# One cast and one store for each weight piece, and another order of turns, in a two-layer decoder trunk on eight cores

### Which function is being tuned?

```python
def swiglu(x, w_gate, w_up, w_down):            # D_FF = 2816
    return (jax.nn.silu(x @ w_gate) * (x @ w_up)) @ w_down

for layer in range(2):
    f = swiglu(rms_norm(h, g_in), ffn_w_gate[layer, 0], ffn_w_up[layer, 0], ffn_w_down[layer, 0])
    h = h + 0.5 * rms_norm(f, g_out)
    hn = rms_norm(h, norm_mix[layer, 0])
    if layer == 0:   # conv of width 4, two block-diagonal gates, h_t = a_t h_(t-1) + u_t
        m = rglru_mixer(hn, ...)
    else:            # 16 heads of 64, 2 key/value heads, causal window 128, a sink per head
        m = swa_sink_attention(hn, ...)
    h = h + rms_norm(m, norm_mix[layer, 1])
    f = swiglu(rms_norm(h, g_in2), ffn_w_gate[layer, 1], ffn_w_up[layer, 1], ffn_w_down[layer, 1])
    h = h + 0.5 * rms_norm(f, g_out2)
```

### Which lines change?

Every group is stored by the first tile that casts it, so each piece is cast once and copied ever after. In the last sub-layer of a tile, the squares, the statistics and their spread for the tile that comes next in the stream are done at gate/up pieces 16, 18 and 20, where they were done at 12, 13 and 14. All four lists of turns are new; the first runs of the list of TensorE are shown (the runs alternate between stream 0 and stream 1).

```diff
-KEPT_FROM = (2, 0, 2, 1, 1, 2, 2, 2, 2, 2, 2, 2, 2, 2, 2, 2, 0, 0, 0, 2, 2, 0, 2, 2, 2, 0, 2, 2, 2, 0)
+KEPT_FROM = (0,) * 30
...
-SQUARES_AT = 12
-STATS_AT = 13
-SPREAD_AT = 14
+SQUARES_AT = 16
+STATS_AT = 18
+SPREAD_AT = 20
...
 PE_RUNS = (
-    35, 1, 7, 1, 84, 2, 1, 7, 1, 9, 1, 8, 1, 4, 1, 2, 15, 9, 4, 5, 4, 9, 8, 14, 4, 2, 8, 14, 4, 1, 1, 11, 15, 2, 1, 5,
...
+    31, 1, 6, 1, 5, 84, 19, 4, 65, 2, 1, 4, 1, 10, 1, 6, 1, 5, 16, 6, 4, 3, 1, 1, 1, 1, 18, 1, 4, 2, 5, 11, 15, 2, 1,
...
 ACT_RUNS = (
...
 DVE_RUNS = (
...
 POOL_TURNS = (
...
```

More of the change, by code:

```diff
@@ L52 @@
 PE_RUNS = (
[51 rows of a table removed]
[33 rows of a table added]
 )
 ACT_RUNS = (
[26 rows of a table removed]
[25 rows of a table added]
 )
 DVE_RUNS = (
[42 rows of a table removed]
[40 rows of a table added]
 )
 POOL_TURNS = (
-    "22222222222222222222222222222222222222222220000222222222222222222222222222222222222200020222222221211122222222"
-    "22222222222222222222222222221211212222222002020222222222222222222222222222222222222222222222222222221211212222"
-    "22220020202222222222202000000000200200020020000000000000002222200200222222211211222222222221121121122111112111"
-    "11111112111211211211121222212112122200000000222222222222222222222222222222220200202222222211111112122200002222"
-    "22222112121222222222222222222222211112200200222222222222222222211112222200000000000000000000000000000000000000"
-    "00221211212222222211111212211111111111111211211211211112121221111000000000000111111110000111111110000111100000"
-    "00000000000000000000000000000000000111111111111111111111111111111111111111100000000000011111111000011111111000"
-    "011110000000000000000000000000000000000000000111111111111111111111111111111111111111100001111"
+    "22222222222222222222222222222222222220000222222222212112122222000022222222222222222222221121212222222002020222"
+    "22222222222222222222222221111220202020000000000020020020002000000000000002022222220002011112222222222221121211"
+    "21112111111111111211211121121112112221111000000000000111111000101111111110000111100000000000000000000000000000"
+    "00000000000111111111111111111111111111111111111111100000000000011111000101111111111000011110000000000000000000"
+    "00000000000000000000011111111111111111111111111111111111111110000000000001111111000101111111100001111000000000"
+    "0000000000000000000000000000000111111111111111111111111111111111111111100001111"
 )
```

### Where does the old version spend its time?

The page is one execution under the profiler, slowest core; times in us unless marked ns, Lnnn a source line. Parts: engine busy times, 40 slices in busy tenths (PEclk is TensorE's granted clock), DMA queues, the critical chain, the costliest instruction groups (busy, mean ns, idle before and its releaser), DMA issues.

```text
span 4649.6 us, 74983 instructions; the slowest of 8 cores (4642.6 to 4649.6 us)
## 1 busy us (share of the span) xinstructions
PE 4497.9 (97%) x24036; PEld 2067.6 (44%) x24512; DVE 2469.1 (53%) x5029; ACT 1924.2 (41%) x3829; POOL 902.6 (19%) x871
## 2 busy tenths in 40 slices
PE   7999999999999999999999999999999999999998
PEld 3444444444444444444444444444444444444443
DVE  4565626565365552656445565365642756526553
ACT  2457224452263722445127272254522636225451
POOL 1121213451111110325000100041400010004141
PEclk9999999999999999999999999999999999999999
DMA  9999999879987997568646444435364544443443
GB/s 188 177 188 157 149 174 160 190 159 230 201 210 187 227 230 203 152 178 215 202 140 176 139 154 148 152 129 174 123 190 152 169 139 153 150 149 124 140 136 119
DMA packets 228589, 782.62 MB, mean 168 GB/s; under 512 B 24560, under 2 KB 24816, under 8 KB 228208
## 3 DMA queue, kind: packets, MB, share of 16 engines
q1 hardware_dynamic: 149632, 531.87, 34.4%
q0 software_dynamic: 63216, 216.56, 29.8%
q10 hardware_dynamic: 15360, 29.36, 2.0%
HBM read 871.02 MB, written 110.62 MB: 211 GB/s over the span
## 4 chain that ended last, share of the span: by engine, by line
PE 87%; DMA 4%; DVE 4%; issue 3%; ACT 1%; POOL 1%; ACTq 0%; SPq 0%; DVEq 0%; another core or an unknown queue 0%; POOLq 0%
PE psall L441 56%; PE psall L508 25%; DMA W<-wgu 2%; DVE FB L982 1%; PE psall L581 1%; PE psall L455 1%; PE psall L556 1%; DVE X L987 1%; DMA X<-xT 1%; DMA outT<-X 1%; PE psall L604 1%; DMA W<-bgu 1%; PE psall L591 1%; PE psall L465 0%; POOL FB L1203 0%
## 5 line engine op out<-in xcount | busy, mean ns | idle before, releaser
L441 PE MATMUL psall<-XN,W 128*128 128x512 bf16 x12551 | 2868.4, 381 | 70.6 <-DVE SG L1019 33.4
L441 PEld LDWEIGHTS psall<-XN,W 128*128 128x128 bf16 x12864 | 1250.2, 98 | 1549.4 <-issue 95.8
L508 PE MATMUL psall<-BIG,W 128*128 128x512 bf16 x5493 | 1255.0, 380 | 16.5 <-DVE SG L1019 5.2
L708 ACT ACTIVATE SG<-psall 128x512 f32<-128x512 f32 x704 | 419.6, 597 | 1351.8 <-PE psall L441 1310.9
L1019 DVE SCALAR_TENSOR_TENSOR SG<-SG,psall 128x512 f32<-128x512 f32 x704 | 480.4, 683 | 699.6 <-ACT SG L708 697.3
L508 PEld LDWEIGHTS psall<-BIG,W 128*128 128x128 bf16 x5632 | 544.7, 98 | 657.8 <-issue 15.4
L1025 DVE TENSOR_TENSOR BIG<-SG,psall 128x512 bf16<-128x512 f32 x704 | 481.6, 684 | 372.5 <-PE psall L441 351.8
L1187 POOL TENSOR_TENSOR X<-X,FB 128x512 f32<-128x512 f32 x168 | 249.0, 1483 | 1924.6 <-DVE FB L982 1922.4
L716 ACT ACTIVATE FB<-psall 128x512 f32<-128x512 f32 x256 | 152.7, 596 | 780.3 <-PE psall L508 772.5
L924 DVE TENSOR_SCALAR NR<-psall 128x128 f32<-128x128 f32 x96 | 27.9, 291 | 637.6 <-PE psall L455 637.2
L1244 POOL DMA_DIRECT2D W<-wgu x228 | 122.2, 538 | 829.0 <-PE psall L441 511.0
(11 more groups left out here) (121 smaller groups left out, 2716.0 us busy)
## 6 DMA issues: line engine op xcount, KB each, us to landing
W<-bgu SPq DMA_DIRECT2D x476, 512.0 KB, 3.6
W<-bdn SPq DMA_DIRECT2D x248, 512.0 KB, 3.4
W<-wgu POOLq DMA_DIRECT2D x228, 512.0 KB, 9.3
W<-bmix SPq DMA_DIRECT2D x113, 512.0 KB, 3.6
W<-wdn POOLq DMA_DIRECT2D x104, 512.0 KB, 9.4
bgu<-W SPq DMA_DIRECT2D x88, 512.0 KB, 10.4
W<-wmix POOLq DMA_DIRECT2D x55, 512.0 KB, 10.0
bdn<-W SPq DMA_DIRECT2D x44, 512.0 KB, 11.1
```

The costliest lines, as they stand in the source:

```text
L441: ins = mm(PS[b], lhsT=W[:, slot, col0 + kc * 128:col0 + (kc + 1) * 128], rhs=src[:, kc, :], start=kc == 0, stop=kc == 7)
L508: ins = mm(PS[b], lhsT=W[:, slot, q * 128:(q + 1) * 128], rhs=K.A[s][:, j, :], start=j == 0, stop=j == NFF - 1)
L708: f(out=SG[:, h % 2, :], in_=PS[K.bank_of[s, "gate", h]], func=AF.Tanh, scale=0.5).then_inc(g["tanh"], 1)
```

### How fast was the old version?

| | before |
|---|---|
| time, median of 3 runs | 4754.66 us (4657.42 to 5325.72) |
| profiled execution: time / span | 4650.64 / 4649.6 us |
| spans of the 8 cores | 4642.6 to 4649.6 us |
| granted TensorE clock | 0.992 to 0.994 |
| busy TensorE, VectorE, ScalarE, GpSimd | 97%, 53%, 41%, 19% |
| HBM read / written | 871.02 / 110.62 MB |
| casts: gate/up, down, mixer | 228, 104, 55 (and 4 of half size) |
| copies: gate/up, down, mixer | 476, 248, 113 (and 28 of half size) |
| stores: gate/up, down, mixer | 88, 44, 21 (and 4 of half size) |

### Did it help?

Run time went up by 0.73%.

| | before | changed |
|---|---|---|
| ratio of times, with its 95% interval | 1 | 1.0073 [1.0054, 1.0092] |
| shortest time | 4657.09 us | 4683.48 us |
| median of 9 runs | 4754.66 us | 5016.5 us |
| profiled execution: time / span | 4650.64 / 4649.6 us | 4706.67 / 4705.5 us |
| spans of cores 0 to 3 | 4644.5 to 4649.6 us | 4674.0 to 4684.9 us |

The change makes the kernel slower by 0.7%, clear of the noise: 26 us between the shortest times, some 30 us between the spans of cores 0 to 3. The medians also hold runs in which one die ran at a lower clock, for both kernels, so only the ratio is used, and in the changed kernel's profiled execution cores 4 and 5, the slowest, lost clock at about 3200 to 3400 us.

What follows compares the result with a forecast made beforehand. The prediction took TensorE to bound the kernel almost everywhere, busy 4497.9 of 4649.6 us. Its terms summed as 4650 - 5 + 10 - 25 = 4630 us; it predicted 4635 us, range 4575 to 4735.

Steps and rivals of the forecast that it cites:

- 5 us from the casts that go: Whole kernel: removing casts is worth at most 5 us, as casts held TensorE for 3.9 us in all.
- 10 us lost at the start: First tile pair: some ten pieces before the second tile enters cost 15 us more DMA, partly hidden by prefetch; 10 lost.
- 25 us won by the later turns: Waits for VectorE and ScalarE, 33.4 + 18.8 us: later statistics and new turns give 25 us back.
- TensorE bounds the kernel almost everywhere: Whole kernel: TensorE busy 4497.9 of 4649.6 us, so all idle time together is about 152 us, 3.3%.
- About 420 us of DMA time go, but off the path: DMA queues: 232 loads become copies, freeing 232 x 1.8 = about 420 us, 9% of the span, off the path.
- The strongest way to the other side: First tile pair: TensorE waits, 5.0 against 3.5 us for some 70 pieces; end 4755 us; slower by over 2% 0.15.

### Why the prediction went to the wrong side

The forecast was slightly faster, 4635 us, by three terms: 5 us from the casts that go, 10 us lost at the start, 25 us won by the later turns (they add up to 4630). The kernel became slower, 0.7%.

The main cause of the measured outcome is the new order of turns for the first tile pair. It lets stream 1 enter its first feed-forward after ten weight pieces of stream 0, where before it waited for all of it. Stream 1 then runs 21 of its 22 gate/up pieces in one go, from 68 us on, and casts the last twelve itself, while stream 0 stands still until 144 us. So the streams reach the recurrent mixer at 245 and 320 us, where before it was 165 and 335: when stream 0 is in its mixer, stream 1 has already run out of feed-forward, and soon both are in the mixer. That mixer is long chains of VectorE and ScalarE with short bursts of matmuls between; before, they ran beneath the other stream's feed-forward. In the changed kernel that leaves a hole: TensorE was busy for 60.0 of the 100 us from 300 to 400 us, at a granted clock of 0.75, where before it was 97.0 at 1.00; and by the matmul that the kernel before reached at 480 us the changed one was 61.5 us late. With the new turns up to the matmul that the kernel before reached at 722 us, and the old table, later turns and statistics, the kernel took 1.0142 of its time [1.012, 1.0164], some 66 us more. With the old turns there, the new ones and the later statistics behind them, and the old table of stores, it took 0.9934 [0.9912, 0.9955]. That the order makes the hole is shown by those two runs; that it is the short distance between the streams is read from the timeline. No run with another distance was made, and the new order of TensorE was never tried without that of VectorE and ScalarE.

Point by point:

- "TensorE bounds the kernel almost everywhere": right, but the idle time was overstated. The page before was of a core whose trace lacked 476 of 24512 matmuls. It gave 152 us idle; core 1 of the same execution, with all of them, has 4644.5 - 4530.8 = 114 us.
- About 420 us of DMA time go, but off the path: right. On core 1 the three queues took 66.6% of 4644.5 us before and 57.7% of 4684.9 after, 390 us less (234 casts went, not the 232 of the forecast). With the repeated casts put back and the new turns kept, the ratio was 1.0072 against 1.0073. The shortest times, 35 and 26 us above the kernel before, lean to a gain of some 9 us where 5 were allowed at most; the ratios do not show it.
- 10 us lost at the start, from an early entry of stream 1: this is the step that failed. I priced stream 1's early entry by DMA alone, a cast and a store at 5.0 us against 3.5 us of matmuls, and that part was about right: in the first 200 us the changed kernel waited 4.4 us for copied pieces, and at the 700th matmul, which the kernel before reached at 161 us, it was 7.0 us late. I did not ask what stream 1 would be doing when stream 0 reached the mixer. Measured: 61.5 us late at 480 us, and 76.5 at 893, where a wait of 8.6 us for copied gate/up pieces between 600 and 720 us has come on top.
- The later turns and statistics give 25 us: right in kind and a little low: 28 us by the kernel with the old first turns and the old table; in the changed kernel the lateness shrank by 47 us from its largest value to the end, casting once included. How much is the later statistics and how much the turns was not tried.
- The strongest way to the other side was that cast and store outrun the ring wherever one tile runs alone. The mechanism is real, but the new turns avoid just this: casting once with the old first turns cost 34 to 40 us ahead of 200 us (6 us behind the kernel before instead of 28 ahead with the new later turns; 40 us behind with all old turns, from a single run), in waits of 1 to 2 us for piece after piece. It happened in a kernel that was not the changed one.

So the change trades: the early entry of stream 1 saves the 34 to 40 us that casting once would cost, and pays about 65 us for it in the mixer. What casting once brings by itself with the new turns is too small for the ratios to show.

On the clock in the hole: in 300 to 400 us the gate matmuls of the mixer (L533) took 613 ns each in the mean, against a median of 379 ns over the whole kernel. Matmuls overlap, so their pace says more: sixteen of them between 350 and 400 us kept TensorE busy for 7.14 us, sixteen in the same 50 us of the kernel before for 3.78 us at a granted clock of 1.00. That is half the pace, the lower of the two levels (1.2 and 2.4 GHz). TensorE had sat idle for 10.3 us before the first eight in the hole, which took 3.57 us.

```profile
L418 PE MATMUL psall<-XN,W 128*128 128x512 bf16 x111 | 29.9, 424 | 13.4 <-DVE XN L950 10.2 <-ACT BIG L736 2.3 <-ACT SQ L770 0.5
...
L533 PE MATMUL psall<-SG,W 128*128 128x512 bf16 x32 | 13.9, 613 | 13.6 <-ACT SG L755 13.6
```

These are the groups of that stretch (busy us, mean ns; idle before). So an idle TensorE was charged twice here: once for the wait and once for slow matmuls behind it. The Trainium skill, page "TensorE: Matmul & The Clock Gate", Part 1, says that "the default state is throttled, and activity releases the throttle"; the trace agrees, with a clock of 0.75 in the hole and 0.99 in the next 100 us.

### What carries over to other kernels?

Where two streams share the engines, the distance between them is a resource: here the latency-bound stage of one had to lie under the dense stage of the other, from the first tile on. Before an order of turns is judged by its DMA or its waits alone, lay the stages of both streams side by side for the head, the steady part and the tail. A table that looks like a waste (a weight cast three times) can be what keeps a store out of the one stretch where DMA is full; removing 234 casts that TensorE hardly waited for won too little for the ratios to show with the new turns (9 us between the shortest times), and cost 34 to 40 us with the old first ones. And compare two orders at matmuls where both have done the same work: it shows in one table where time is lost and where it comes back.

### What did the runs show of the hardware?

A cast from float32 to bfloat16 of 512 KB took about 3.5 us of all 16 DMA engines and a plain transfer of that size 1.6: on core 1 of the changed kernel the GpSimd queue, 93.86 MB or 179 pieces of that size, took 13.3% of 4684.9 us, and the SyncE queue, 654.57 MB or 1249 of them, 42.4%. The first figure is an estimate and rather low, as some of those 179 pieces are output, which is not cast. From the kernel before to the one with casts once and all old turns, the casts' queue fell in 20 to 170 us from 86.6% of the engines' time to 69.6% while the other queue rose from 15.8% to 33.1%, and a store of a gate/up piece landed 37.1 us after its issue in the median, where it was 12.8: the stores took their share at once, and the casts that TensorE waited for came later by it. The Trainium skill, page "DMA: Bandwidth & Descriptors", section "SWDGE vs HWDGE vs iDMA", has it that each DMA engine goes round its queues in turn, which fits the time that moved from the one queue to the other here.
